# An mLSTM mixer on eight cores: inputs brought feature-major, and each head's chunk steps and running sequences interleaved with the next head's products

### Which function is being tuned?

```python
def mlstm_mixer(xn, c0, n0, m0, segments, w_in, b_i, b_f, head_g, w_out):   # xn = rmsnorm(x)
    proj = xn @ w_in                      # 2048 -> q 4x256, k 4x256, v 4x512, o 4x512, gi 4, gf 4
    q, k, v, o, gi, gf = jnp.split(proj, MLSTM_SPLITS, axis=-1)
    ...
    log_i = gi + b_i
    log_f = jax.nn.log_sigmoid(gf + b_f)
    h, state = mlstm_chunkwise(q, k * DQK ** -0.5, v, log_i, log_f, state, chunk)   # per segment
    hf = h * lax.rsqrt(jnp.mean(h * h, axis=-1, keepdims=True) + EPS) * head_g
    return (hf * jax.nn.sigmoid(o)) @ w_out, state

# one chunk of one head, from the carried matrix C (256 x 512) and normaliser n (256)
    scores = einsum(q, k) * exp(dmat - m_t)
    num = scores @ v + (q @ C) * w_inter
    den = sum(scores) + w_inter * (q @ n)
    h = num / maximum(abs(den), exp(-m_t))
    C = carry_w * C + (decay * k).T @ v
    n = carry_w * n + sum(decay * k)
```

### What does the change do?

The four barriers are gone. The input is laid out feature-major on the host (`xT`, `xpT`); the kernel takes it in six column groups of 336 to 400, squares it on ScalarE, adds eleven of sixteen squares on GpSimd, sums over partitions with a product by ones in fp32, and scales it on VectorE. The gates' products and head 0's q and k are computed group by group in between. Prefix keys are computed for two heads at a time (512 columns). The token-major k is made by transposing the bf16 kT instead of by a product. The gate o is computed feature-major, and its sigmoid as exp(-ln(1 + exp(-o))) on ScalarE, bounded on VectorE; it is multiplied in after the transposes of the head rows, which are now made chunk by chunk. `fillers` says which products stand in which step: in head h's chunk steps the values of head h+1 and the gates of head h-1, among its running sequences q and k of head h+1. Four states of running sequences are held in SBUF instead of two, and their stores are issued by SyncE instead of GpSimd. TensorE's, ScalarE's and VectorE's programs all follow that order. The later layers are as before, with other buffer numbers.

```diff
+def fillers(h, where, i):
+    if where == "a":
+        if h < 3:
+            return [("v", h + 1, CHUNKS[i - 1][0])] if i else []
+        return [o_groups(2)[2 * i if i < 3 else i + 3]]
+    if where == "b":
+        if h in (1, 2):
+            return o_groups(h - 1)[3 * i:3 * i + 3] if i < 4 else [("flush",)] if i == 4 else []
+        if h == 3:
+            return [o_groups(2)[2 * i + 1]] if i < 3 else []
+        return []
+    if h == 3:
+        return o_groups(3)[i - 1:i] if 1 <= i <= 8 else [("flush",)] if i == 9 else []
+    out = [("v", h + 1, 7)] if i == 0 else [("v", h + 1, 8)] if i == 1 else qk_groups(h + 1)[i - 2:i - 1] if i < 14 else []
+    for step, tiles in ((5, (9, 0, 1, 2)), (7, (3, 4, 5)), (9, (6, 7, 8))):
+        if i == step:
+            out += [("kt", h + 1, t) for t in tiles]
+    return out
...
+            for i in range(6):
+                input_sum(i)
+                if i:
+                    input_products(i - 1)
+            input_products(5)
+            for half in range(2):
+                wb_arrived(1 + half)
+                wk = w_view(1 + half, 16, 512)
+                for t in range(8):
+                    b = take(pe, ("pk", half, t))
+                    for kc in range(16):
+                        ins = pe.matmul(banks[b][:, :], lhsT=XPRE[:, kc, 128 * t:128 * (t + 1)], rhs=wk[:, kc, :], start=(kc == 0), stop=(kc == 15))
+                    ins.then_inc(full[b], 1)
+                w_last[1 + half] = (full[b], uses[b])
...
+            def keys_token_major(h, t):
+                col0, L = TILES[t]
+                tg = group_of(t)
+                for dc in range(2):
+                    drained(pe, ("k", h, tg, dc))
+                b = take(pe, ("kt", h, t), 7)
+                pt = banks[b][:, 0:128].bitcast(BF16)
+                for dc in range(2):
+                    ins = pe.transpose(out=pt[:L, dc * 128:dc * 128 + 128], in_=kT[:, dc, col0:col0 + L], identity=identb[:, :])
+                ins.then_inc(full[b], 1)
...
+            for t in range(8):
+                prefix_v(0, t)
+            for t in (9, 0, 1, 2, 3, 4, 5, 6, 7, 8):
+                v_tile(0, t)
+            prefix_state(0)
+            for h in range(1, 4):
+                for t in range(8):
+                    prefix_v(h, t)
+                    if t == 1 and h > 1:
+                        prefix_state(h - 1)
+            for t in (9, 0, 1, 2, 3, 4, 5, 6, 7, 8):
+                keys_token_major(0, t)
+            prefix_state(3)
+            nring[0] = 2
...
+            def head_rows_to_fm(h, ci):
+                L = CHUNKS[ci][1] if ci < 9 else 128
+                drained(pe, ("a", h, ci))
+                b = take(pe, ("ot", h, ci), 7)
+                pt = banks[b][:, 0:256].bitcast(BF16).rearrange("p (j n) -> p j n", j=4)
+                for c in range(4):
+                    ins = pe.transpose(out=pt[:, c, :L], in_=hrowL[(10 * h + ci) % 2][:L, c * 128:(c + 1) * 128], identity=identb[:L, :L])
+                ins.then_inc(full[b], 1)
...
             for h in range(4):
-                for name in ("q", "k"):
-                    wq = weights(16, 256)
-                    for dc in range(2):
-                        for tg, (c0, ncol) in enumerate(TGS):
-                            b = take(pe, (name, h, dc, tg))
-                            for kc in range(16):
-                                ins = pe.matmul(banks[b][:, :ncol], lhsT=wq[:, kc, dc * 128:(dc + 1) * 128], rhs=XNT[:, kc, c0:c0 + ncol], start=(kc == 0), stop=(kc == 15))
-                            ins.then_inc(full[b], 1)
-                    if name == "k":
-                        for t in range(10):
-                            col0, n = TILES[t]
-                            b = take(pe, ("kt", h, t))
-                            for kc in range(16):
-                                ins = pe.matmul(banks[b][:n, 0:256], lhsT=XNT[:, kc, col0:col0 + n], rhs=wq[:, kc, :], start=(kc == 0), stop=(kc == 15))
-                            ins.then_inc(full[b], 1)
-                    weights_used(b)
-                for name in ("v", "o"):
-                    wv = weights(16, 512)
-                    for t in range(10):
-                        col0, n = TILES[t]
-                        b = take(pe, (name, h, t))
-                        for kc in range(16):
-                            ins = pe.matmul(banks[b][:n, :], lhsT=XNT[:, kc, col0:col0 + n], rhs=wv[:, kc, :], start=(kc == 0), stop=(kc == 15))
-                        ins.then_inc(full[b], 1)
-                    weights_used(b)
-                drained(pe, ("v", h, 9))
-                pe.wait_ge(vd1_ready, 10 * (h + 1))
+                pe.wait_ge(vd1_ready, 3 * (h + 1))
                 for ci, (t, L, j) in enumerate(CHUNKS):
                     col0 = TILES[t][0]
-                    pr = ci % 2
-                    Cb, STb = CbL[pr], STbL[pr]
+                    Cb, STb = CbL[ci % 2], STbL[ci % 2]
+                    V, K = vt(h, t), ktt(h, t)
+                    drained(pe, ("v", h, t))
+                    drained(pe, ("kt", h, t))
+                    scores(h, ci, t, L)
                     for dc in range(2):
-                        b = take(pe, ("c", h, ci, dc), BC[dc])
-                        pe.matmul(banks[b][:, :], lhsT=ktm[:L, t, dc * 128:(dc + 1) * 128], rhs=vdtm[:L, t, 0:512], start=True, stop=True).then_inc(full[b], 1)
-                    b = take(pe, ("n", h, ci), BN)
-                    for dc in range(2):
-                        ins = pe.matmul(banks[b][:, 32 + dc:33 + dc], lhsT=ktm[:L, t, dc * 128:(dc + 1) * 128], rhs=vdtm[:L, t, 512:513], start=True, stop=True)
-                    ins.then_inc(full[b], 1)
-                    b = take(pe, ("s", h, ci), BS)
-                    for dc in range(2):
-                        ins = pe.matmul(banks[b][:L, :L], lhsT=kT[:, dc, col0:col0 + L], rhs=qT[:, dc, col0:col0 + L], start=(dc == 0), stop=(dc == 1))
-                    ins.then_inc(full[b], 1)
-                    bA = take(pe, ("a", h, ci), BA[pr])
-                    bD = take(pe, ("d", h, ci), BD[pr])
+                        b = take(pe, ("c", h, ci, dc), 4 + dc)
+                        pe.matmul(banks[b][:, :], lhsT=K[:L, dc * 128:(dc + 1) * 128], rhs=V[:L, 0:512], start=True, stop=True).then_inc(full[b], 1)
+                    fill(h, "a", ci)
+                    bA = take(pe, ("a", h, ci), 3)
+                    bD = take(pe, ("d", h, ci), 6)
                     drained(pe, ("s", h, ci))
-                    pe.matmul(banks[bA][:L, :], lhsT=STb[:L, :L], rhs=vdtm[:L, t, 0:512], start=True, stop=False)
+                    pe.matmul(banks[bA][:L, :], lhsT=STb[:L, :L], rhs=V[:L, 0:512], start=True, stop=False)
                     pe.wait_ge(cb_ready, 9 * h + ci + 1)
                     for dc in range(2):
                         ins = pe.matmul(banks[bA][:L, :], lhsT=qT[:, dc, col0:col0 + L], rhs=Cb[:, dc, 0:512], start=False, stop=(dc == 1))
                     ins.then_inc(full[bA], 1)
-                    pe.matmul(banks[bD][:L, 0:1], lhsT=STb[:L, :L], rhs=vdtm[:L, t, 512:513], start=True, stop=False)
+                    for dc in range(2):
+                        pe.matmul(banks[bD][:, 32 + dc:33 + dc], lhsT=K[:L, dc * 128:(dc + 1) * 128], rhs=V[:L, 512:513], start=True, stop=True)
+                    pe.matmul(banks[bD][:L, 0:1], lhsT=STb[:L, :L], rhs=V[:L, 512:513], start=True, stop=False)
                     for dc in range(2):
                         ins = pe.matmul(banks[bD][:L, 0:1], lhsT=qT[:, dc, col0:col0 + L], rhs=Cb[:, dc, 512:513], start=False, stop=(dc == 1))
                     ins.then_inc(full[bD], 1)
-                t, col0, STb = 8, TILES[8][0], STbL[1]
-                b = take(pe, ("s", h, 9), BS)
-                for dc in range(2):
-                    ins = pe.matmul(banks[b][:, 0:128], lhsT=kT[:, dc, col0:col0 + 128], rhs=qT[:, dc, col0:col0 + 128], start=(dc == 0), stop=(dc == 1))
-                ins.then_inc(full[b], 1)
-                bA = take(pe, ("a", h, 9), BA[1])
-                bD = take(pe, ("d", h, 9), BD[1])
-                bN = take(pe, ("n", h, 9), BN)
+                    if ci:
+                        head_rows_to_fm(h, ci - 1)
+                    elif h:
+                        head_rows_to_fm(h - 1, 9)
+                    fill(h, "b", ci)
...
-                pe.wait_ge(og_done, 10 * (h + 1))
-                for ti in range(10):
-                    n = TILES[ti][1]
-                    b = take(pe, ("ot", h, ti))
-                    ptb = banks[b][:, 0:256].bitcast(BF16).rearrange("p (j n) -> p j n", j=4)
-                    for c in range(4):
-                        ins = pe.transpose(out=ptb[:, c, :n], in_=og[:n, ti, c * 128:(c + 1) * 128], identity=identb[:n, :n])
-                    ins.then_inc(full[b], 1)
+                        b = take(pe, ("cq", h, q, dc), 4 + dc)
```

(134 more changed lines are left out.)

848 lines of the change are left out of this document (489 added, 359 removed).

### What did one profiled run look like?

How to read it: one execution, slowest core, us unless ns; L and a number is a source line. 1 busy time by engine, 2 the same in 40 slices (tenths; PEclk the granted TensorE clock), 3 DMA queues, 4 the chain that set the end, 5 groups by cost and what they waited for, 6 DMA issues and landing times.

```text
span 4165.1 us, 55519 instructions; the slowest of 8 cores (4124.7 to 4165.1 us)
## 1 busy us (share of the span) xinstructions
PE 3478.4 (84%) x20312; PEld 1992.4 (48%) x20312; DVE 1420.3 (34%) x2670; ACT 947.5 (23%) x1928; POOL 478.3 (11%) x473
## 2 busy tenths in 40 slices
PE   3589954936738639899999999989889999999995
PEld 3355522513314215455555555555445666666663
DVE  3310052232431433333223333456433223333244
ACT  5321132132232333410110001251242110001112
POOL 0000001011010112300000000145331000000002
PEclk6789965957858759999999999999999999999998
DMA  5234415325344553863544334495577434324427
GB/s 135 71 41 61 66 21 162 51 54 144 41 106 102 81 157 73 161 101 63 82 73 70 61 48 75 81 195 87 89 157 134 82 66 77 61 45 77 82 42 182
DMA packets 253535, 370.47 MB, mean 89 GB/s; under 512 B 12216, under 2 KB 209080, under 8 KB 251064
## 3 DMA queue, kind: packets, MB, share of 16 engines
q0 software_dynamic: 198432, 270.94, 38.5%
q1 hardware_dynamic: 54840, 95.98, 8.2%
HBM read 491.35 MB, written 75.83 MB: 136 GB/s over the span
## 4 chain that ended last, share of the span: by engine, by line
PE 67%; DMA 11%; DVE 8%; ACT 7%; issue 4%; POOL 1%; DVEq 0%; ACTq 0%; POOLq 0%; SPq 0%
PE bank L456 23%; PE bank L435 21%; DMA ACC<-sc 4%; PE bank L607 4%; PE bank L591 3%; PE bank L420 3%; DVE ACC L1152 3%; PE bank L561 3%; DMA ACC<-hscr 3%; PE bank L469 2%; PE bank L598 2%; DMA Z<-w_down 2%; PE bank L554 1%; DMA ACC<-xT 1%; PE bank L396 1%
## 5 line engine op out<-in xcount | busy, mean ns | idle before, releaser
L435 PE MATMUL bank<-Z,WB 128*128 128x384 bf16 (+1 forms) x6144 | 1016.7, 328 | 14.8 <-DMA WB<-w_up 8.8
L456 PE MATMUL bank<-Z 128*128 128x384 bf16 (+1 forms) x6144 | 1013.0, 328 | 12.7 <-DMA Z<-w_down 6.5
L435 PEld LDWEIGHTS bank<-Z,WB 128*128 128x128 bf16 x6144 | 602.8, 98 | 425.9 <-issue 25.0
L456 PEld LDWEIGHTS bank<-Z 128*128 128x128 bf16 x6144 | 602.1, 98 | 420.8 <-issue 18.6
L778 ACT ACTIVATE Z<-Z 128x384 bf16<-128x384 bf16 (+1 forms) x384 | 201.1, 524 | 1648.9 <-DVE Z L955 1648.7
L966 DVE TENSOR_TENSOR ACC<-ACC,bank 128x384 f32<-128x384 f32 (+1 forms) x672 | 373.6, 556 | 475.7 <-PE bank L456 475.7
L955 DVE SCALAR_TENSOR_TENSOR Z<-bank,SCR 128x384 bf16<-128x384 f32 (+1 forms) x384 | 214.9, 560 | 735.0 <-PE bank L435 735.0
L607 PE MATMUL bank<-WB,Z 128*128 128x512 bf16 (+1 forms) x1280 | 278.2, 379 | 0.0
L659 PE MATMUL bank<-ACC,SCR 128*128 128x512 bf16 x128 | 66.6, 588 | 189.3 <-ACT ACC L900 189.3
L1264 POOL TENSOR_TENSOR SCR<-SCR 128x384 f32<-128x384 f32 (+1 forms) x147 | 149.7, 1018 | 437.2 <-ACT SCR L767 424.0
L607 PEld LDWEIGHTS bank<-WB,Z 128*128 128x128 bf16 (+1 forms) x1280 | 122.9, 97 | 154.2 <-issue 6.0
(11 more groups left out here) (203 smaller groups left out, 2967.9 us busy)
## 6 DMA issues: line engine op xcount, KB each, us to landing
WB<-w_up POOLq DMA_DIRECT2D x32, 2048.0 KB, 16.2
Z<-w_down POOLq DMA_DIRECT2D x32, 2048.0 KB, 22.9
ACC<-sc SPq DMA_DIRECT2D x64, 512.0 KB, 4.3
o_cs<-ACC POOLq DMA_DIRECT2D x64, 512.0 KB, 5.1
WB<-w_in POOLq DMA_DIRECT2D x12, 2048.0 KB, 16.9
ACC<-hscr POOLq DMA_DIRECT2D x32, 768.0 KB, 9.6
hscr<-ACC SPq DMA_DIRECT2D x28, 768.0 KB, 6.0
WB<-w_in POOLq DMA_DIRECT2D x12, 1024.0 KB, 9.6
```

What stands on the lines that cost most here:

```text
L435: ins = pe.matmul(banks[b][:, :w], lhsT=wv[:, kc, fc * 128:(fc + 1) * 128], rhs=ACT2[:, kc, c0:c0 + w], start=(kc == 0), stop=(kc == 15))
L456: ins = pe.matmul(banks[b][:, :w], lhsT=wv[:, kc % 4, f * 128:(f + 1) * 128], rhs=hid[:, kc, c0:c0 + w], start=(kc == 0), stop=(kc == 7))
```

### How long did it take before?

| what | us |
|---|---|
| median of 3 runs | 4178.87 |
| the profiled execution, its own time | 4166.65 |
| its span, slowest core (core 6) | 4165.1 |
| TensorE busy over the span | 3478.4 |
| stage 1, to the last transposes in the chain of waits | about 160 |
| gates of stage 2, start of the first product group on L529 | 161.44 |
| stage 3, its first product group on L554 | 231.29 |
| last DMA of stage 4 (o_ns) starts | 1563.92 |

### What was predicted before the run?

No engine was full in the mixer's first 1566 us; its new stages summed to 987, 580 less. With about 50 kept back, 4179 - 530 gave about 3650 us, range 3540 to 3780.

### What happened to the run time?

The edit saved 11.1% of the run time.

The changed kernel takes 3789.01 us in the median of its four timed runs (3716.05 to 4089.01), and its ratio to the kernel before is 0.889, 95% interval 0.8808 to 0.8972. The median is that high because half of these runs fell into a slower state of the chip that strikes the kernel before as well; undisturbed, the kernel took 3716.05, 3726.79 and, in a further run, 3698.26, and the ratio compares undisturbed runs only. The profiled execution took 3716.05 us, against 4166.65 before: 451 less.

The account below looks back on a forecast made before the run.

Parts of the forecast that it names:

- 90 us of products and 45 of reciprocals: In a head of the kernel before, lasting 283 us: products take some 90 us, reciprocals 45, the latter removed by the change.
- Input stage: Start of the new mixer: 19 MB plus weights at about 135 GB/s, gates and head 0's q and k inside, 170 us.
- Prefix with head 0's values: Prefix keys and values, head 0's values and initial states, products at full clock, with transposes: 225 us.
- Chunk steps: In the four heads: 57 us each in heads 0 and 3, 85 each in heads 1 and 2, 284 in all.
- sequences of 72 us a head: Running sequences in each head: paced by their states, 4.4 us each, so 72 us a head, 288 in all.
- a tail of 20: End of the new mixer, after the heads: 20 us.
- the 987 us: Whole new mixer: its stages together 987 us against 1566 before, 580 us less.
- The 50 us that had been held back: Mixer: about 50 us reserved for TensorE's clock, granted at 0.5 to 0.7, and for fillers delaying the in-order chain.
- behind the mixer, which was to cost the same: Everything that follows the mixer: claimed to cost the same as before.

Follow-up runs that it names:

- run 190: Not a run number: the kernel after with the same products in blocks, foretold 190 us slower; measured ratio 0.9084, profiled run 3797.3 us.

### Why was the prediction right in its direction and 70 us short?

**The main cause of the outcome is that TensorE's idle time in the mixer fell from 564 to 228 us and its busy time from 1002 to 864, and no one part of the change did it.** Some 80 of the 137 us of busy time are the same matmuls of the chunk steps and sequences, shorter at a granted clock that rose as the gaps closed; some 60 are the token-major k product, 71 us before, for which 11 us of transposes stand now; the other differences cancel. The mixer ends 476 us earlier, of which some 20 are lost again before the MLP. By the traces, 195 us are won before head 0's first chunk step (371 us instead of 566) and 281 in the four heads behind it (719 instead of 1000).

- **Ahead of the first chunk step, 195 us.** The input without row tiles and transposes, with the gates' products and head 0's q and k laid into it, brings the first prefix product from 231.3 to 140.5 us. The rest is q and k that are no longer in the way (33 us), the gate product moved on to head 1's steps (35), the token-major k product of 17.6 us, the reciprocals' overhang of 16 and a barrier of some 14; some 12 us go against it, head 0's key transposes (8) and a later start of the steps. This part is read from two traces and not tried alone.
- **Weaving: 81 us.** With the same products put in blocks between the steps the kernel took 3797 us instead of 3716. I had thought it the core of the change, and said ahead of that run 190 us. It pays in the chunk steps, 71 us instead of 114 in a head: bare, they leave TensorE idle for nearly half of the time and the DMA engines for two thirds. Among the running sequences, which keep the DMA engines 94% busy by themselves, it paid nothing as it was ordered: up to 123 us for sequences, q and k, which take 107 in blocks. That is the order's doing and not the stretch's: with the three orders of the list further down mended, the same stretch of the heads 0 to 2 took some 84, 74 and 72 us.
- **States four deep instead of two: 117 us in the version in blocks** (3914 against 3797). Against the kernel before, the sequences of a head fall only from 76 to 64 us. With two states in the version in blocks they took 85 to 88 in the heads 0 to 2, so part of what depth brings makes up for something else in the change, most likely that the stores have moved to the loading queue; no run shows that alone.
- **What the rest of the heads' 281 us is.** Apart from weaving, depth and reciprocals, the bare chunk steps of a head fell from 54 us to the 45 that they take in blocks, and the token-major k product of 17.6 us became transposes of 8 to 9. These two are read from traces, and the parts overlap, so they do not add up exactly.
- **The reciprocals.** The prediction divided a head into 90 us of products and 45 of reciprocals behind them. Put alone into the kernel before, ScalarE's sigmoid saved 53 us in all, 8 to 16 us a head. The chain of waits named the reciprocals for some 43 us, but the products last 120 us and not 90, and the last 31 of them ran beneath the reciprocals and would have been next on the chain. The sum was added up from the new mixer's stages and does not hang on this reading. The Trainium skill's page "VectorE: DVE Perf Modes" (First, the fixed hardware budget) says that reciprocal is an iterated divide with a repeat count of 8; the trace fits that, with 3.353 us for 128x512 against 0.426 for the add of the same tile, eight times as long.

**Where the sum held.** Input stage: 170 us foretold, 140.5 measured. Prefix with head 0's values: 225 foretold, 225.5 measured (140.5 to 366). Chunk steps: 284 foretold, 54 + 71 + 71 + 67 = 263 measured. The first and the last were too high by 30 and 21 us, and that was luck for the total: it hid a third of the miss that follows.

**The step that failed: sequences of 72 us a head with q and k free beneath them, and a tail of 20.** It said 308 us in all; measured are 122 + 123 + 106 + 112 = 463. The pace itself could be had: with three orders mended at once the sequences took 74, 71, 69 and 87 us from their first product to their last, with the fillers inside, where the changed kernel took 100, 99, 107 and 97. Three things that the diff shows, and that the sum left out, held the changed kernel above it:

- ScalarE copies a filler's product out ahead of the next state's bf16 copy, so state copy 1.15, matmuls and hand-over 1.3, filler 2.6 and copy-out 0.45 stand one behind another: 5.5 us a sequence, where 4.4 were assumed. With the two swapped the pace fell to 3.6 where nothing else held it, and the kernel took 3705 us, 11 less.
- The final prompt state and its 256 single values are stored ahead of the first sequence's new state on the same queue. The chain then waits 19 to 36 us a head for the first stores of new states. Stored behind, VectorE's wait for stores fell from 121.4 to 10.8 us.
- Two weight buffers: the values' weights of the head after next can start only when q and k of the next are done, and are wanted at once. 28.2 and 26.8 us of pure waiting. With only a quarter of these weights loaded both waits were gone, and the kernel took 3696 us, 20 less.

Removing the second alone moved the time by nothing measurable: the weights were then waited for 35 us each, and head 2's steps ran at a lower clock. All three together, with the values laid later in the steps instead of smaller weights, gave 54 us (68 in the profiled runs) and not the 110 or more that I expected of them: the sequences gave back 102 us from their first products to their last, but the stretches between them, which lost the 55 us of waiting for weights, came out 22 us longer all the same, as their steps grew. Which packing of fillers keeps both was not tried.

So the mixer ended 105 us later than the 987 us to which the stages had been added up: 155 over in the sequences, 51 under elsewhere. The 50 us that had been held back for TensorE's clock and for fillers in the way covered half of that. Another 20 or so were lost behind the mixer, which was to cost the same: the first blocks of the output projection are loaded only when the last gate's weights are free, and the chain waits 48.3 us for them. At 3698 to 3727 us the kernel is 48 to 77 us above the number given, inside the range of 3540 to 3780; the median, 3789, is just above it.

### What carries over to other kernels?

Before you book a gain for an engine's pieces on the chain of waits, ask what ran beneath them: the gain ends where the next engine's work ends (8 to 16 of some 43 us here). Weaving paid at once in the steps that were bound by latency. In the stretch that transfers already filled it paid nothing until the orders of copies and stores beside it were mended. So in an in-order engine put the copy that feeds the serial chain ahead of the filler's copy-out, and keep other stores on the queue away from the moment at which a burst of loads and stores starts. Measure such mends together, since each alone hands its time to the next wait, and look at what a mend does to the stretch from which it takes its fillers.

### What did the hardware show that was not expected?

- Sixteen 0.5 MB states in and out per head, with no products between them, ran at 257 GB/s on the slowest core with its DMA engines 94% busy, and at 259 to 278 on the other seven in the same 63 us; the kernel before reached 203 on its slowest core (626 to 709 us).
- A 0.5 MB store and a store of 256 single values (1 KB) ahead of a burst of loads and stores held their queue: 49 GB/s moved in the 20 us from the burst's start, 219 in the same 20 us with both stores put elsewhere. In head 0 all their packets had gone by 418 us, and then none moved on this core until 427, though the next store had been issued at 420.9. The kernel before has the same order, and its chain waits 12.6 to 14.2 us for the first loads behind the two stores, and some 4.4 for the later ones. The two stores were moved together, so which of them holds the queue was not told apart. The Trainium skill's page "DMA: Bandwidth & Descriptors" (Rules for kernel authors) says that a non-contiguous last dimension becomes one descriptor per element. The trace agrees as far as it shows packets: between 415 and 418 us, when only these two stores were under way, the core's queues moved 544 packets, 288 of them under 512 bytes.
- TensorE's granted clock in the mixer rose from 0.74 to 0.91 of 2.4 GHz in the mean as its gaps closed. In blocks it was 0.50, which is 1.2 GHz, through the bare chunk steps, where TensorE was busy 28 of 50 us, and 0.98 in the products behind them.
